# Sample scores of four pages in one block of TensorE, with six filler products where the second two pages stood

## The chip, the cores and the metric

The kernel runs on one core of one Trainium2 chip. The metric is the device time of one execution in microseconds, as the median of several runs. Lower is better. Before the change three runs gave 1346.77, 1349.92 and 1351.34 us, so the median is 1349.92 us.

## What is computed

One layer of a decoder for two groups of requests that share the weights: a prompt of 512 tokens and eight sample requests of four new tokens each, which read 4,096 cached tokens in pages of 128. The layer is a gated feed-forward half step, a mixer of two branches (an mLSTM and a multi-head attention over a low-rank latent), and a second feed-forward half step. The change concerns the attention of the sample requests, and touches the order in which the attention of the prompt stands around it:

```python
def mla_scores(q_lat, q_rope, ckv, krope):
    s = jnp.einsum('bthc,bsc->bhts', q_lat, ckv) + jnp.einsum('bthr,bsr->bhts', q_rope, krope)
    return s.astype(jnp.float32) * SM_SCALE

def mla_sample(q_lat, q_rope, ckv_past, kr_past, ckv_new, kr_new):
    s_past = mla_scores(q_lat, q_rope, ckv_past, kr_past)
    s_new = mla_scores(q_lat, q_rope, ckv_new, kr_new)
    ...
    p = jax.nn.softmax(jnp.concatenate([s_past, s_new], axis=-1), axis=-1).astype(ckv_new.dtype)
    return jnp.einsum('bhts,bsc->bthc', p[..., :P], ckv_past) + jnp.einsum('bhts,bsc->bthc', p[..., P:], ckv_new)
```

The prompt's attention (`mla_prompt`) has the same scores, over blocks of 128 queries with a causal mask, a softmax, and the sum over the latent rows.

## The kernel before

Every engine has a program of its own, written out by hand; engines wait for each other through counting semaphores. No scheduler moves anything: the order on an engine is the order in which its block calls its helpers. On TensorE (`pe`) that is the loop over the four pairs `p` of heads, and in it over heads `h`, at lines 1316 to 1342.

In this part TensorE runs three things in turn:

- the attention of the prompt for head `h`: `two_scores(h, 0)` and `two_scores(h, 2)` (lines 1214 and 1218) make the scores of query blocks 0, 1 and of 2, 3; `turn(h, i)` (line 1012) transposes the weights of block `i`; `values(h, i)` (line 1232) multiplies them with the latent rows;
- the attention of the samples. A step `m` takes four pages of 128 cached tokens for four requests at once. `sample_scores(m, qs)` makes the scores of the pages `qs`: for each page four products against the latent part (line 1254) and eight against the rotary part (line 1258), all with 32 columns of weights, so that the four requests lie side by side in the array. `sample_turn(m)` (line 1012, tile `prob`) transposes the weights, `sample_values(m)` (line 1286) multiplies them. A head `h` of the loop carries two such steps, `m0` and `m1`, 16 in all;
- `dense(n)`: the next `n` products of the combined input projection (line 1112), 128 by 128 weights and 272 columns each. They depend on little, and fill the time until the softmax of the other two is done on VectorE and ScalarE.

A product in float32 counts twice in the trace (two passes), so `two_scores` shows eight matmuls and a page of `sample_scores` 24.

VectorE (`dve`) runs, for a head, `highest(h, 0)`, `highest(h, 1)` (mask, row maximum), `sample_highest(m0)`, `normalise(h, 0)`, `highest(h, 2)`, `highest(h, 3)`, `normalise(h, 1)` (lines 2850 to 2858), and after these its share of 18 filler products. ScalarE runs `take` (copies a block of scores out of PSUM, line 1997), `expo` (line 2002) and `sample_exp` (line 2022) in a like order. `turn(h, i)` waits for `normalise(h, i)` by the semaphore `pr_ready`:

```python
            def turn(h, i):

                pe.wait_ge(pr_ready, 4 * h + i + 1)
```

A page of keys for the scores is loaded on the queue of SyncE (line 446) into one of two buffers, and the load for step `c` may start when the scores of step `c - 2` are done (`s_ready`).

Of the kernel before, what the change touches and what calls it, by code (L numbers as in the profile page):

```python
# [80 lines left out]
def step_of(c):  # L81
    return c + 1 + c // NCH
# [50 lines left out]
def layer(nc, xT, w_gu1, w_dn1, w_in, w_out, w_gu2, w_dn2, w_pair, w_uv, vecs_d, consts_d, c0, m0_d, pages_d,  # L133
# [5 lines left out]
    with ExitStack() as ctx:  # L139
# [422 lines left out]
        def _(sp):  # L562
            def weight_units(name, u, n):

                first, _, tiles, _, _ = STAGE[name]
                for j in range(n):
                    if not isinstance(u, int) or first + u + j >= 2:
                        sp.wait_ge(w_split, u + (first + j - 1))
                    src = weights[name][u + j][:, 0:tiles * P] if isinstance(u, int) else one(weights[name], u + j)
                    sp.dma_start(raw[:, j % 2, 0:tiles * P], src).then_inc(w_landed[j % 2], 16)  # L570
# [216 lines left out]
        def _(pe):  # L787
# [334 lines left out]
            def dense(n):  # L1122
                for _ in range(n):
                    next(feed, None)
# [70 lines left out]
            def next_query(h, late):  # L1195

                p = h // 2 + 1
                if p < HB // 2:
                    if h % 2 and late:
                        latent_queries(p)  # L1200
                    else:
                        query(p, 2 * (h % 2) + late)

            def two_scores(h, i):

                if i == 0:
                    pe.wait_ge(a_read, A.taken(f"ql{h // 2}1"))
                    pe.wait_ge(qr_ready, h // 2 + 1)
                    pe.wait_ge(kr_ready, 1)
                bs = []  # L1210
                for c in (i, i + 1):
                    n = (c + 1) * P
                    b = bank_a(f"sc{h}{c}")
                    nc.tensor.matmul(b[:, 0:n], ql[:, h % 2, c * P:n], ckvT[:, 0:n], start=True, stop=False)
                    bs.append((c, n, b))
                for c, n, b in bs:
                    g = slice(ROPE, P) if (h + c) % 2 else slice(0, ROPE)
                    nc.tensor.matmul(b[:, 0:n], (qr_turned if c % 2 else qr)[g, c * P:n], krT[g, 0:n],
                                     start=False, stop=True).then_inc(a_ready, 1)

            def turn(h, i):

                pe.wait_ge(pr_ready, 4 * h + i + 1)
                blocks(bank_a(f"tr{h}{i}"), [pr[:, PR_AT[i] + j * P:PR_AT[i] + (j + 1) * P] for j in range(i + 1)])\
                    .then_inc(a_ready, 1)

            def values(h, i):

                o = bank_v(f"o{h}") if i == 0 else V.bank(f"o{h}")
                pe.wait_ge(a_read, A.taken(f"tr{h}{i}"))  # L1230
                for j in range(i + 1):
                    ins = nc.tensor.matmul(o[:, i * P:(i + 1) * P], ckvtok[:, j, :], prT[:, i % 2, j * P:(j + 1) * P],
                                           start=j == 0, stop=j == i)
                if i == NT - 1:
                    ins.then_inc(v_ready, 1)

            def sample_scores(m, qs=(0,)):

                g, c = m // PER, m - m // PER - 1
                if qs[0] == 0 and m:  # L1240
                    pe.wait_ge(s_read, m)
                for q in qs:
                    if m % PER:
                        pe.wait_ge(key_landed[c % 2][q], 64 * (c // 2 + 1))
                    rows_of = [s_bank[j * HT_T:(j + 1) * HT_T, :] for j in range(4)]
                    if m % PER == 0:
                        for j, r in enumerate(rows_of):
                            nc.tensor.matmul(r[:, 0:NS], qlat_s[:, 4 * g + j, :], ckvT[:, SEQ:T], start=True, stop=False)
                        for j, r in enumerate(rows_of):
                            ins = nc.tensor.matmul(r[:, 0:NS], qrope_s[:, 0, 4 * g + j, :], krT[:, SEQ:T],  # L1250
                                                   start=False, stop=True)
                    else:
                        for j, r in enumerate(rows_of):
                            nc.tensor.matmul(r[:, q * PAGE:(q + 1) * PAGE], qlat_s[:, 4 * g + j, :],
                                             pg[c % 2][:, q, j, 0:PAGE], start=q == 0, stop=False)
                        for u in range(2):
                            for j, r in enumerate(rows_of):
                                ins = nc.tensor.matmul(r[:, q * PAGE + u * ROPE:q * PAGE + (u + 1) * ROPE],
                                                       qrope_s[:, u, 4 * g + j, :], pg[c % 2][:, q, j, PAGE:PAGE + ROPE],
                                                       start=False, stop=q == 3 and u == 1)  # L1260
                if m % PER == 0 or qs[-1] == 3:
                    ins.then_inc(s_ready, 1)

            def sample_turn(m):

                pe.wait_ge(s_read, m + 1)
                if m:
                    pe.wait_ge(o_read, o_filled(m) - 1)
                if m % PER == 0:
                    ins = nc.tensor.transpose(o_bank[0:NS, 0:P], prob[:, m % 2, 0:NS], ident)  # L1270
                else:
                    ins = blocks(o_bank, tiles_of(prob[:, m % 2, :]))
                ins.then_inc(turn_ready, 1)

            def sample_values(m):

                c = m - m // PER - 1
                pe.wait_ge(turn_read, m + 1)
                if m % PER == 0:
                    nc.tensor.matmul(o_bank[:, 0:P], probT[0:NS, m % 2, 0:P], ckvtok[0:NS, NT, :], start=True, stop=True)\  # L1280
                        .then_inc(o_ready, 1)
                    return
                for q in range(4):
                    pe.wait_ge(lat_landed[c % 2][q], 64 * (c // 2 + 1))
                    for j in range(4):
                        ins = nc.tensor.matmul(o_bank[j * HT_T:(j + 1) * HT_T, 0:P],
                                               probT[:, m % 2, q * P + j * HT_T:q * P + (j + 1) * HT_T],
                                               pg[c % 2][:, q, j, PAGE + ROPE:PGW], start=q == 0, stop=q == 3)
                    ins.then_inc(pg_used if q < 3 else o_ready, 1)

            def sample_new(m):

                sample_scores(m)
                dense(6)
                if m:
                    sample_finish(0)
                dense(6)
                sample_turn(m)
                dense(6)
                sample_values(m)  # L1300
# [14 lines left out]
            for p in range(HB // 2):  # L1315
                if p % 2 == 0:
                    sample_new(PER * (p // 2))
                for h in (2 * p, 2 * p + 1):
                    m0, m1 = step_of(2 * h), step_of(2 * h + 1)
                    sample_scores(m0, (0, 1))  # L1320
                    two_scores(h, 0)
                    sample_scores(m0, (2, 3))
                    two_scores(h, 2)
                    dense(18)
                    sample_turn(m0)
                    turn(h, 0)
                    turn(h, 1)
                    dense(13)
                    next_query(h, 0)
                    dense(13)  # L1330
                    sample_values(m0)
                    sample_scores(m1, (0, 1))
                    values(h, 0)
                    values(h, 1)
                    turn(h, 2)
                    sample_scores(m1, (2, 3))
                    turn(h, 3)
                    values(h, 2)
                    dense(18)
                    sample_turn(m1)  # L1340
                    values(h, 3)
                    dense(13)
                    next_query(h, 1)
                    dense(13)
                    sample_values(m1)
# [193 lines left out]
        def _(act):  # L1539
# [143 lines left out]
            def gate_up(name, norm):  # L1683

                u0, _, _, g0, _ = STAGE[name]
                q = GU_STAGE[name]
                forms = x_forms_hi(q)
# [1655 lines left out]
```

## Time and profile before

| | before |
|---|---|
| median of three runs | 1349.92 us (1346.77 to 1351.34) |
| span of the profiled execution | 1348.4 us |
| TensorE busy, of the span | 1312.0 us (97%) |
| VectorE busy, of the span | 946.7 us (70%) |
| ScalarE busy, of the span | 591.0 us (44%) |
| TensorE clock, share of full speed | 0.995 over the span |
| stretch of the loop over heads | 487.4 to 723.9 us |

For the profiled execution no time but its span is given; it lies 1.5 us, 0.1%, under the median, and inside the three runs. A matmul's row in the timeline begins when its stream begins; its end is modelled, so two matmuls in a row overlap, and what a matmul really occupies of the engine is the distance from its start to the next start. That distance, not the busy time, is what is read here. PEld is the loading of weights, which runs beside the matmul before it.

### The profile page before, as it was taken

To read this page: it belongs to the slowest core of one execution; us is meant where nothing else is said; L and a number is where in the kernel's file an instruction comes from. 1 tells how busy PE (TensorE), PEld (TensorE's weight loads), DVE (VectorE), ACT (ScalarE), POOL (GpSimd) and SP (SyncE) were. 2 spreads that over 40 slices of the span, in tenths; PEclk is the share of its full clock that TensorE was granted. 3 is DMA by queue.
4 is the path that set the end of the run, shared out by engine and by line. 5 is a ranking of instruction groups with operands and counts; after the bars stand their busy time and mean duration, and the time that the engine had idled before them with its cause. 6 is when DMAs were issued, how large, how long until landed. Compare 5 with 4: busy or idle time off the path is not lost. (4 is left out here: it accounts for less than half of the span.)

```text
span 1348.4 us, 30483 instructions
## 1 busy us (share of the span) xinstructions
PE 1312.0 (97%) x11641; PEld 1230.2 (91%) x11641; DVE 946.7 (70%) x1833; ACT 591.0 (44%) x1127; POOL 144.5 (11%) x275
## 2 busy tenths in 40 slices
PE   8999999999999999999999999989899999999997
PEld 8999999999989968878889888868899999999996
DVE  5999889984497544554554466665789998889456
ACT  5454555652355334444342332233554555555323
POOL 0000000000004005555551000000000000000000
PEclk9999999999999999999999999999999999999999
DMA  4233223322246627777676233224242322223322
GB/s 157 99 116 105 95 94 126 117 87 87 90 190 203 212 82 229 228 218 216 204 227 233 75 124 143 86 93 139 100 176 83 121 95 95 95 104 109 112 87 100
DMA packets 85978, 180.30 MB, mean 134 GB/s; under 512 B 12681, under 2 KB 47498, under 8 KB 83786
## 3 DMA queue, kind: packets, MB, share of 16 engines
q1 hardware_dynamic: 77642, 161.56, 35.8%
q0 software_dynamic: 8192, 16.79, 4.4%
q8 instruction: 93, 1.52, 0.5%
q14 instruction: 51, 0.42, 0.1%
HBM read 162.01 MB, written 16.30 MB: 132 GB/s over the span
## 5 line engine op out<-in xcount | busy, mean ns | idle before, releaser
L1035 PE MATMUL acc<-x_forms,pair_w 128*128 128x272 f32 x1728 | 273.1, 288 | 0.0
L1035 PEld LDWEIGHTS acc<-x_forms,pair_w 128*128 128x128 f32 x1728 | 244.3, 188 | 0.0
L1112 PE MATMUL acc<-x_hi,w_hi 128*128 128x272 f32 x656 | 199.5, 304 | 0.0
L1112 PE MATMUL acc<-x_hi,w_lo 128*128 128x272 f32 x656 | 191.7, 292 | 0.0
L1112 PE MATMUL acc<-x_lo,w_hi 128*128 128x272 f32 x656 | 191.6, 292 | 0.0
L2225 DVE TENSOR_TENSOR w_lo<-w_raw,w_hi 128x1024 fp32r<-128x1024 f32 (+1 forms) x92 | 108.2, 1176 | 100.7 <-ACT w_hi L1552 100.4
L457 POOL DMA_DIRECT2D pg<-in_lat x256 | 137.7, 538 | 198.4 <-issue 132.8
L1552 ACT ACTIVATE w_hi<-w_raw 128x1024 fp32r<-128x1024 f32 (+1 forms) x92 | 93.0, 1018 | 106.5 <-PE acc L1112 51.3
L1112 PEld LDWEIGHTS acc<-x_hi,w_hi 128*128 128x128 f32 x656 | 123.6, 188 | 9.5 <-issue 7.9
L1112 PEld LDWEIGHTS acc<-x_lo,w_hi 128*128 128x128 f32 x656 | 123.7, 188 | 5.2 <-issue 4.7
L1112 PEld LDWEIGHTS acc<-x_hi,w_lo 128*128 128x128 f32 x656 | 123.5, 188 | 3.6 <-issue 3.6
L1035 PE MATMUL acc<-x_r,pair_w 128*128 128x272 f32 x384 | 110.6, 288 | 0.0
L2330 DVE TENSOR_TENSOR pair_w<-w_pair,pair_w 128x512 fp32r<-128x512 f32 x128 | 88.2, 689 | 23.0 <-ACT pair_w L1653 19.7
L957 PE MATMUL acc<-h_hi,w_hi 128*128 128x272 f32 x448 | 97.2, 288 | 0.4 <-DVE w_lo L2225 0.4
L957 PE MATMUL acc<-h_hi,w_lo 128*128 128x272 f32 x448 | 96.7, 288 | 0.0
L957 PE MATMUL acc<-h_lo,w_hi 128*128 128x272 f32 x448 | 96.7, 287 | 0.0
L1653 ACT ACTIVATE pair_w<-w_pair 128x512 fp32r<-128x512 f32 x128 | 80.2, 628 | 35.3 <-PE acc L1035 23.3
L1653 ACT ACTIVATE pair_w<-pair_s 128x512 fp32r<-128x512 f32 x96 | 60.3, 632 | 72.6 <-DVE pair_s L2361 32.4
L1035 PE MATMUL bank_a<-x_forms,pair_w 128*128 128x272 f32 x576 | 80.4, 289 | 0.0
L1035 PEld LDWEIGHTS bank_a<-x_forms,pair_w 128*128 128x128 f32 x576 | 75.5, 188 | 0.0
L2696 DVE TENSOR_TENSOR gt<-acc,rpre 128x272 f32<-128x272 f32 x64 | 27.9, 437 | 64.0 <-PE acc L1112 63.9
L1035 PEld LDWEIGHTS acc<-x_r,pair_w 128*128 128x128 f32 x384 | 72.3, 188 | 0.0
(434 smaller groups left out, 2865.3 us busy)
## 6 DMA issues: line engine op xcount, KB each, us to landing
w_pair<-in_w_gu SPq DMA_DIRECT2D x68, 512.0 KB, 4.2
pg<-in_key_t SPq DMA_DIRECT2D x256, 96.0 KB, 2.5
w_raw<-in_w_in SPq DMA_DIRECT2D x44, 512.0 KB, 4.6
pg<-in_lat POOLq DMA_DIRECT2D x256, 64.0 KB, 2.7
w_raw<-in_w_dn SPq DMA_DIRECT2D x32, 448.0 KB, 3.4
w_raw<-in_w_gu SPq DMA_DIRECT2D x20, 512.0 KB, 3.4
block_raw<-in_w_dn SPq DMA_DIRECT2D x32, 256.0 KB, 3.6
x_mid<-x SPq DMA_DIRECT2D x2, 2176.0 KB, 8.8
```

Of the source, the lines that this page charges most:

```text
L457: eng.dma_start(pg[c % 2][:, q, j, PAGE + ROPE:PGW], one(lat, page_of(eng, c, q, j)))\
L957: ins = nc.tensor.matmul(acc[u // 2 % 2][:, a, 0:HT], w[:, u % 2, n * P:(n + 1) * P], v[:, k, HALF[a]], start=start and n == 0 and term == ...
L1035: ins = nc.tensor.matmul(bank, w[:, k * P:(k + 1) * P], v[:, k, :], start=start and k == 0 and term == 0, stop=k == KD // 2 - 1 and term == 2,
L1112: ins = nc.tensor.matmul(acc[0][:, a, 0:HT], w[:, i % 2, k * P:(k + 1) * P], v[:, k, a * HT:(a + 1) * HT], start=k == 0 and term == 0, sto ...
L1552: nc.scalar.activation(whi[:, slot, 0:tiles * P], raw[:, slot, 0:tiles * P], ACT.Copy)\
L1653: nc.scalar.activation(pair_weight_hi(s, n), pair_form(s, n), ACT.Copy).then_inc(pair_hi, 1)
L2225: nc.vector.tensor_tensor(wlo[:, slot, 0:tiles * P], raw[:, slot, 0:tiles * P], f32(whi[:, slot, 0:tiles * P]), ALU.subtract).then_inc(w_s ...
L2330: nc.vector.tensor_tensor(lo, pair_form(s, n), f32(hi), ALU.subtract).then_inc(pair_split, 1)
L2696: nc.vector.tensor_tensor(out, src, r, ALU.mult).then_inc(d_read, 1)
```

## The change

In the loop over heads, each step's scores of all four pages now stand in one block where the first two pages stood. Where the second two pages stood, six filler products stand, and the 18 that follow a little later become 12. The number of instructions on each engine is the same, and VectorE, ScalarE, GpSimd and SyncE keep their order instruction for instruction.

```diff
                 for h in (2 * p, 2 * p + 1):
                     m0, m1 = step_of(2 * h), step_of(2 * h + 1)
-                    sample_scores(m0, (0, 1))
+                    sample_scores(m0, range(4))
                     two_scores(h, 0)
-                    sample_scores(m0, (2, 3))
+                    dense(6)
                     two_scores(h, 2)
-                    dense(18)
+                    dense(12)
                     sample_turn(m0)
                     turn(h, 0)
                     turn(h, 1)
@@
                     next_query(h, 0)
                     dense(13)
                     sample_values(m0)
-                    sample_scores(m1, (0, 1))
+                    sample_scores(m1, range(4))
                     values(h, 0)
                     values(h, 1)
                     turn(h, 2)
-                    sample_scores(m1, (2, 3))
+                    dense(6)
                     turn(h, 3)
                     values(h, 2)
-                    dense(18)
+                    dense(12)
                     sample_turn(m1)
                     values(h, 3)
                     dense(13)
```

TensorE, the first step `m0` of the first head, before. L1254 and L1258 are a page of sample scores, L1214 and L1218 the prompt's scores, of blocks 0 and 1 first (128 and 256 columns), then of 2 and 3 (384 and 512):

```order
L1254 MATMUL acc<-pg_88,qlat_s 32x128 x4
L1258 MATMUL acc<-pg_88,qrope_s 32x64 x8
L1214 MATMUL bank_a<-ckvT,ql 128x128
L1214 MATMUL bank_a<-ckvT,ql 128x256
L1218 MATMUL bank_a<-krT,rt 128x128
L1218 MATMUL bank_a<-krT,qr_turned 128x256
L1254 MATMUL acc<-pg_88,qlat_s 32x128 x4
L1258 MATMUL acc<-pg_88,qrope_s 32x64 x8
L1254 MATMUL acc<-pg_88,qlat_s 32x128 x4
L1258 MATMUL acc<-pg_88,qrope_s 32x64 x8
L1214 MATMUL bank_a<-ckvT,ql 128x384
L1214 MATMUL bank_a<-ckvT,ql 128x512
```

The same place after the change; L1112 is a filler product, of which six stand here:

```order
L1254 MATMUL acc<-pg_88,qlat_s 32x128 x4
L1258 MATMUL acc<-pg_88,qrope_s 32x64 x8
L1214 MATMUL bank_a<-ckvT,ql 128x128
L1214 MATMUL bank_a<-ckvT,ql 128x256
L1218 MATMUL bank_a<-krT,rt 128x128
L1218 MATMUL bank_a<-krT,qr_turned 128x256
L1112 MATMUL acc<-x_hi,w_hi 128x272
L1112 MATMUL acc<-x_lo,w_hi 128x272
...
L1214 MATMUL bank_a<-ckvT,ql 128x384
L1214 MATMUL bank_a<-ckvT,ql 128x512
```

Four pages instead of two now stand ahead of the first `two_scores`, and six filler products instead of two pages stand between it and the second.

TensorE, the second step `m1` of the same head, before. L1232 is `values(h, 0)` and `values(h, 1)`, the L1012 rows are `turn(h, 2)` (three products) and `turn(h, 3)` (four):

```order
L1258 MATMUL acc<-pg_89,qrope_s 32x64 x8
L1232 MATMUL acc<-prT,ckvtok 128x128 x3
L1012 MATMUL bank_a<-consts,pr 128x128 x3
L1254 MATMUL acc<-pg_89,qlat_s 32x128 x4
L1258 MATMUL acc<-pg_89,qrope_s 32x64 x8
L1254 MATMUL acc<-pg_89,qlat_s 32x128 x4
L1258 MATMUL acc<-pg_89,qrope_s 32x64 x8
L1012 MATMUL bank_a<-consts,pr 128x128 x4
L1232 MATMUL acc<-prT,ckvtok 128x128 x3
```

The same place after the change:

```order
L1258 MATMUL acc<-pg_89,qrope_s 32x64 x8
L1232 MATMUL acc<-prT,ckvtok 128x128 x3
L1012 MATMUL bank_a<-consts,pr 128x128 x3
...
L1112 MATMUL acc<-x_lo,w_hi 128x272
L1112 MATMUL acc<-x_hi,w_lo 128x272
L1012 MATMUL bank_a<-consts,pr 128x128 x4
L1232 MATMUL acc<-prT,ckvtok 128x128 x3
```

The two pages between `turn(h, 2)` and `turn(h, 3)` have gone ahead of `values(h, 0)`, and six filler products, of which the first four are left out here, stand in their place.

## Rows read from the trace of the kernel before

**Rows 1.** Page, part 1: busy time (share of the span) and instructions of each engine.
```profile
PE 1312.0 (97%) x11641; PEld 1230.2 (91%) x11641; DVE 946.7 (70%) x1833; ACT 591.0 (44%) x1127; POOL 144.5 (11%) x275
```

**Rows 2.** Busy time (instructions) by engine, TensorE clock, DMA share, GB/s: loop over heads.
```profile
487.40:723.90 236.50, 235.57 (x3278) 193.82 (x3277) 116.88 (x314) 99.85 (x240) 120.40 (x224) 1.00 0.71 210
```

**Rows 3.** Timeline, TensorE, step m0 of head 1: start, length (us), engine, line, operation.
```profile
516.99 0.40 PE L1254 MATMUL acc<-pg,qlat_s 128*32 128x128 f32 x8
...
517.43 0.40 PE L1254 MATMUL acc<-pg,qlat_s 128*32 128x128 f32 x8
...
517.99 0.92 PE L1214 MATMUL bank_a<-ckvT,ql 128*128 128x128 f32 x4
...
519.16 0.38 PE L1218 MATMUL bank_a<-krT,qr_turned 64*128 64x256 f32 x1
519.47 0.42 PE L1254 MATMUL acc<-pg,qlat_s 128*32 128x128 f32 x8
...
520.49 1.77 PE L1214 MATMUL bank_a<-ckvT,ql 128*128 128x384 f32 x4
...
522.73 0.59 PE L1218 MATMUL bank_a<-krT,qr_turned 64*128 64x512 f32 x1
523.25 0.39 PE L1112 MATMUL acc<-x_lo,w_hi 128*128 128x272 f32 x1
523.49 0.28 PE L1112 MATMUL acc<-x_hi,w_lo 128*128 128x272 f32 x1
...
525.61 0.60 PE L1012 MATMUL acc<-consts,prob 128*128 128x128 f32 x4
526.05 0.74 PE L1012 MATMUL bank_a<-consts,pr 128*128 128x128 f32 x3
```

**Rows 4.** Timeline, ScalarE and VectorE, same step: take of block 2, normalise of block 1.
```profile
523.14 0.98 ACT L1997 ACTIVATE pr<-bank_a 128x384 f32<-128x384 f32 x2 [1.19 <-PE bank_a L1218]
...
525.94 0.35 DVE L2858 TENSOR_SCALAR pr<-pr,sst 128x256 f32<-128x256 f32 x1
```

**Rows 5.** Timeline, weight load of turn(1) in that step, with the idle time before it.
```profile
526.35 0.20 PEld L1012 LDWEIGHTS bank_a<-consts,pr 128*128 128x128 f32 x2 [0.27 <-DVE pr L2858]
```

**Rows 6.** Line L2858 (normalise) by itself: who waited for it (us in total, times).
```profile
  PEld bank_a L1012: 2.2, 8
```

**Rows 7.** Timeline, TensorE, step m1 of head 1, with the sample values ahead of it.
```profile
531.71 1.08 PE L1286 MATMUL acc<-pg,probT 128*32 128x128 f32 x32
532.61 0.40 PE L1254 MATMUL acc<-pg,qlat_s 128*32 128x128 f32 x8
...
533.61 0.94 PE L1232 MATMUL acc<-prT,ckvtok 128*128 128x128 f32 x6
534.38 0.49 PE L1012 MATMUL bank_a<-consts,pr 128*128 128x128 f32 x3
534.80 0.42 PE L1254 MATMUL acc<-pg,qlat_s 128*32 128x128 f32 x8
...
535.82 0.66 PE L1012 MATMUL bank_a<-consts,pr 128*128 128x128 f32 x4
536.32 0.83 PE L1232 MATMUL acc<-prT,ckvtok 128*128 128x128 f32 x6
536.91 0.37 PE L1112 MATMUL acc<-x_hi,w_hi 128*128 128x272 f32 x1
...
539.26 0.60 PE L1012 MATMUL acc<-consts,prob 128*128 128x128 f32 x4
```

**Rows 8.** Timeline, TensorE, head 1: a query product of 512 columns behind filler.
```profile
528.27 1.88 PE L1183 MATMUL bank_a<-cq,wp 128*128 128x512 f32 x4
```

**Rows 9.** Last step's key pages: issues, its last page's scores; page, part 6: to landing.
```profile
696.25 13.01 SPq L446 DMA_DIRECT2D pg<-in_key_t  x16
...
714.19 0.40 PE L1254 MATMUL acc<-pg,qlat_s 128*32 128x128 f32 x8
...
pg<-in_key_t SPq DMA_DIRECT2D x256, 96.0 KB, 2.5
```

## The prediction, made before the changed kernel ran

> **What bounds the kernel now.** I read the page first: TensorE is busy 97% of the span, no other engine over 70% [rows 1]. Then the table of stretches for the loop over heads, the only place that the diff touches: 235.57 of 236.50 us busy, at the full clock [rows 2]. So here TensorE bounds, and each 0.1 us that a step adds or loses on it is kept, 16 times over. But "busy" hides two things, since ends of matmuls are modelled. So I went on to the timeline and took distances from start to start, which show what a change of neighbours costs; and to the waits, which show who keeps TensorE waiting. There stands one entry that the page rounds away: the weight load of `turn(h, 1)` waits for `normalise(h, 1)` on VectorE, 2.2 us in 8 times, once in every head [rows 6], 0.27 us in the head shown [rows 5]. Of that, TensorE loses about 0.2: `turn(h, 0)` starts at 526.05 and `turn(h, 1)` at 526.35, 0.30 later, where four such products before it took 0.44, 0.11 each [rows 3, 5].
>
> That small wait is the main thing to see. The page counts TensorE as full, and yet one point in each head is set by another chain: second `two_scores` on TensorE, `take` of block 2 on ScalarE from 523.14, then VectorE's `highest(h, 2)`, `highest(h, 3)` and `normalise(h, 1)`, which ends at 525.94 + 0.35 = 526.29 [rows 4], and the load at 526.35 [rows 5]. From the start of `two_scores(h, 2)` at 520.49 [rows 3] that is 5.86 us. Nothing that TensorE does meanwhile shortens it.
>
> **Step m0: TensorE's own work.** All numbers from [rows 3] unless said.
> - A page in the middle of a block takes 517.43 - 516.99 = 0.44 us. The block of two pages that follows other sample products takes 1.00 (516.99 to 517.99), the one that stands alone 1.02 (519.47 to 520.49). Four pages in one block: 1.00 + 2 x 0.44 = 1.88, against 2.02 before. The block's exit is paid once.
> - First `two_scores`: 519.47 - 517.99 = 1.48, unchanged in length if its exit to filler costs what its exit to pages does. It does by bounds from the same rows: 512 columns stream in 0.43 us (four of them take 1.88 with a last one of 0.59, so 1.29 / 3 [rows 8]), 256 in 0.215. The last product before pages leaves 0.31 to the next start (519.16 to 519.47), 0.09 over its stream; the one before filler leaves 0.52 (522.73 to 523.25), also 0.09 over.
> - Six filler products: the first takes 0.24 (523.25 to 523.49), the others (525.61 - 523.49) / 17 = 0.125. Six: 0.24 + 5 x 0.125 = 0.86. The other twelve: 2.36 - 6 x 0.125 = 1.61.
> - Second `two_scores`: 523.25 - 520.49 = 2.76 behind pages. Its first four products have 1.18 us from first to fourth start (1.77 less the last one's length, which I take as the 0.59 of a 512-column product) for 384 + 384 + 512 columns, which stream in 1.075. So some 0.105 is the first load that cannot be hidden behind pages. A query product behind filler shows no such surplus [rows 8]. I take 2.76 - 0.105 = 2.655; the ends are 2.655 and 2.76, since no row has just this pair.
>
> TensorE alone from the step's start to `sample_turn`: before 525.61 - 516.99 = 8.62; after 1.88 + 1.48 + 0.86 + 2.655 + 1.61 = 8.485. A gain of 0.135.
>
> **Step m0: the chain.** But `two_scores(h, 2)` now starts at 1.88 + 1.48 + 0.86 = 4.22 us from the step's start instead of 520.49 - 516.99 = 3.50. It is 0.72 later, since four pages stand ahead of it and the six filler products take nearly what two pages took; 0.105 of this comes back inside it. So `normalise(h, 1)` ends 0.615 later, and `turn(h, 1)` with it: at 9.975 instead of 526.35 - 516.99 = 9.36. TensorE would be there at 8.485 + 0.44 + 0.11 = 9.03, and stands for about 0.95 us instead of 0.2. In place of a gain of 0.135 stands a loss of 0.615; it is bounded by 0.615 and 0.72 (nothing comes back).
>
> Who is queued behind that wait: on TensorE everything, the filler among it; on ScalarE and VectorE the rest of `expo`, `normalise` and the copies for the sample weights, whose takers (`sample_values(m0)`, `turn(h, 2)`) stand five to eight us later. What could be late next on the way: `sample_turn(m0)` needs `sample_exp`, which stands after both `take`s on ScalarE, but it is over before the chain. The first softmax chain moves by 0.88 with the first `two_scores` and keeps its VectorE work ahead of the second chain. I count nothing for these.
>
> **Step m1.** From [rows 7]. Before: 539.26 - 532.61 = 6.65. After: pages 1.00 + 0.88 = 1.88; values 0.77; `turn(h, 2)` and six filler products 3 x 0.11 + 6 x 0.125 = 1.08; `turn(h, 3)` 0.44, as four such products take behind filler [rows 3]; values 0.59; twelve filler 2.35 - 0.75 = 1.60. Sum 6.36, a gain of 0.29. I take 0.28, since starts behind filler scatter by some hundredths. Here two edges of a page block vanish (0.42 for three transposes that should take 0.33, and 0.14 in the block itself), and the edges to filler cost nearly nothing. No wait stands in these rows: `values(h, 2)` needs ScalarE's copy of `turn(h, 2)`, which loses some 0.4 us of room.
>
> **The sum.** 8 x 0.615 - 8 x 0.28 = 4.9 - 2.2 = **+2.7 us**. The profiled execution's own time is its span; it would go from 1348.4 to 1351.1. It lies 1.5 us under the median of the runs, and on the median I say 1349.9 + 2.7 = 1352.6.
>
> **Keys.** Pages 2 and 3 are wanted some 1.3 to 1.6 us earlier within a step (the last of m1 at 0.88 + 0.44 = 1.32 from its start, and now some 2.66). The tightest place is the last step: its 16 loads are issued until 696.25 + 13.01 = 709.3 and land by about 711.8 [rows 9]; the scores of its last page start at 714.19 and would want it at 712.9 plus what the loop has lost. The cover is about 1 us or more; if it goes, one step waits by the difference, once. I count nothing.
>
> **Rivals.**
> *TensorE's own sum decides* (faster). If the wait in [rows 6] did not grow, the gain would be 8 x (0.135 + 0.28) = 3.3 us: 1346.6. For it speaks a TensorE at 99.6% in this stretch; against it, that `normalise(h, 1)` ends 0.06 us ahead of the load in the head shown and the wait comes in all eight. Chance 0.10. The Trainium skill supports this rival: "TensorEngine Tiling (Array Packing)", section Key Properties, says that changing the tiling mode drains TensorE, so fewer changes between 32-column tiles and the full array should pay; the rows agree that an edge costs, about 0.2 us, but the rule is silent on who waits for the score.
> *The edges save nothing* (slower). The surplus at the pages' edges could belong to whatever comes next (a full-width weight load behind another kind of product) and appear again at the filler's edges. Place: behind `turn(h, 2)` and behind the first `two_scores`. Then m1 gains 0 and m0 loses 0.615 + 0.14 = 0.755: +6.0 us, 1355.9. It decides from the point where m1 gains under some 0.1 us. Against it: filler behind transposes and values in [rows 7] starts without a gap (values 0.59 for six products of 0.11). Chance 0.13.
> *Long runs of small products starve* (slower). The longest run now is 80 in a row, sample values then two pages, from 531.71 to 533.61: 28 ns each in the values, 21 in the pages [rows 7]; it becomes 128. If the 48 more ran at the values' rate, 28 instead of 18 ns (0.44 / 24), that were 0.46 us a step, +7.4 and more. Against it: the second page of a run is as quick as the first. Chance 0.05. The Trainium skill ("TensorE: Matmul & The Clock Gate", section "Wait — 56ns, not 53.3ns?") gives some 62 ns of sequencer time for a matmul when hardware decode is off; 18 ns for a product in this trace shows that it does not hold here.
> Keys too late, or the order not as written, get 0.02 together.
>
> **How the numbers follow.** The forecast has 0.70. 0.3% is 4 us, about what a measurement of this kernel can tell from no change. The forecast's +2.7 lies under that, with its bound of +3.5 (0.72 in place of 0.615) and the scatter of three runs (4.6 us end to end) reaching over it; of its 0.70 I give 0.61 to "same", 0.08 to slower, 0.01 to faster. The first rival adds 0.06 to same and 0.04 to faster, the second 0.02 to same and 0.11 to slower, the rest 0.01 and 0.06. Same 0.70, slower 0.25, faster 0.05. The range leaves out the first rival and the starving: from 1347.5, below the forecast by the scatter, to 1357.0, over the second rival.
>
> **What would show it.** In the profile after: weight loads of L1012 wait for L2858 eight times still, but 8 us in all instead of 2.2; from the step's start to `turn(h, 1)` 9.97 instead of 9.36; step m1 6.37 instead of 6.65; a block of four pages 1.88; `two_scores(h, 2)` 2.66. If the wait for L2858 stays near 2 us, the chain is wrong; if m1 is not shorter, the edges are.

## The result, and the profile after

The kernel after takes 1352.74 us as the median of 20 runs (1350.37 to 1355.71), the kernel before 1350.3 us in 20 runs beside them (1346.77 to 1352.59). The ratio is 1.0022, 95% interval 1.0014 to 1.003: slower by 2.4 us or about 0.2%. The interval does not reach 1, so the kernel after is slower, and all of it lies within the 0.3% that the prediction took as no change. The profiled execution went from 1348.4 to 1350.2 us.

Below are the span, and part 1 of the page of the kernel after (busy time, share and instructions of each engine), which answer to [rows 1]:

```profile
span 1350.2 us, 30483 instructions
PE 1314.0 (97%) x11641; PEld 1232.3 (91%) x11641; DVE 946.7 (70%) x1833; ACT 590.0 (44%) x1127; POOL 144.6 (11%) x275
```

The same instructions, and TensorE's share is still 97%. This page alone would say that nothing happened but 2 us more work. What changed shows in the timeline of TensorE in step `m0` of head 1, which answers to [rows 3] (start, length in us, engine, line, operation, idle time ahead of it):

```profile
515.80 0.40 PE L1254 MATMUL acc<-pg,qlat_s 128*32 128x128 f32 x8
...
517.68 0.92 PE L1214 MATMUL bank_a<-ckvT,ql 128*128 128x128 f32 x4
...
519.16 0.39 PE L1112 MATMUL acc<-x_lo,w_hi 128*128 128x272 f32 x1
...
520.03 1.67 PE L1214 MATMUL bank_a<-ckvT,ql 128*128 128x384 f32 x4
...
522.68 0.39 PE L1112 MATMUL acc<-x_lo,w_hi 128*128 128x272 f32 x1
...
524.45 0.66 PE L1012 MATMUL acc<-consts,prob 128*128 128x128 f32 x4
524.94 0.27 PE L1012 MATMUL bank_a<-consts,pr 128*128 128x128 f32 x1
525.79 0.44 PE L1012 MATMUL bank_a<-consts,pr 128*128 128x128 f32 x2 [0.57 <-DVE pr L2858]
```

Four pages take 517.68 - 515.80 = 1.88 us, `two_scores(h, 0)` 1.48, six filler products 0.87, `two_scores(h, 2)` 522.68 - 520.03 = 2.65. `two_scores(h, 2)` starts 4.23 us after the step's start instead of 3.50, and `turn(h, 1)` at 525.79 - 515.80 = 9.99 instead of 9.36. The mean over the eight heads is 9.99 against 9.38. `turn(h, 0)` to `turn(h, 1)` took 0.30 us before [rows 3, 5]; now it is 0.85, with the wait for `normalise(h, 1)` standing in TensorE's own row.

The other engines of this chain (answers to [rows 4, 5]): ScalarE's `take` of block 2, VectorE's `normalise(h, 1)`, the weight load of `turn(h, 1)`:

```profile
522.57 0.98 ACT L1997 ACTIVATE pr<-bank_a 128x384 f32<-128x384 f32 x2 [0.93 <-PE bank_a L1218]
...
525.38 0.35 DVE L2858 TENSOR_SCALAR pr<-pr,sst 128x256 f32<-128x256 f32 x1
...
525.78 0.20 PEld L1012 LDWEIGHTS bank_a<-consts,pr 128*128 128x128 f32 x2 [0.81 <-DVE pr L2858]
```

From the start of `two_scores(h, 2)` to `turn(h, 1)` it is 525.79 - 520.03 = 5.76 us, 0.10 less than before. The same 0.10 is gone from the first four products of `two_scores(h, 2)`, whose row is 1.67 us long instead of 1.77 [rows 3], now that they stand behind filler and not behind pages. The waits of the weight loads in the whole loop (us in total, times, longest), which answer to [rows 6]:

```profile
PEld bank_a L1012 <- DVE pr L2858: 6.5, 8, 0.8
...
PEld acc L1012 <- ACT prob L2022: 1.7, 8, 0.2
```

The second is `sample_turn(m0)`, which waits 0.2 us for the samples' weights in each head. That comes out of the same slack ahead of `turn(h, 1)`, and so moves nothing. The two together are 8.2 us.

In step `m1` of head 1 (answer to [rows 7]):

```profile
532.05 0.40 PE L1254 MATMUL acc<-pg,qlat_s 128*32 128x128 f32 x8
...
533.93 0.94 PE L1232 MATMUL acc<-prT,ckvtok 128*128 128x128 f32 x6
534.70 0.49 PE L1012 MATMUL bank_a<-consts,pr 128*128 128x128 f32 x3
534.95 0.37 PE L1112 MATMUL acc<-x_hi,w_hi 128*128 128x272 f32 x1
...
535.78 0.60 PE L1012 MATMUL bank_a<-consts,pr 128*128 128x128 f32 x4
536.22 0.83 PE L1232 MATMUL acc<-prT,ckvtok 128*128 128x128 f32 x6
...
538.39 0.60 PE L1012 MATMUL acc<-consts,prob 128*128 128x128 f32 x4
```

The step takes 538.39 - 532.05 = 6.34 us instead of 6.65; the mean over the eight heads is 6.35 instead of 6.64. The block of four pages takes 1.88 instead of 1.00 + 1.02, 0.14 less. The three products of `turn(h, 2)` take 0.25 up to the filler, where up to a page they took 0.42. The four of `turn(h, 3)` take 0.44 behind filler instead of 0.50 behind a page. The six filler products give 0.08 of this back: they take 0.83, where six in the middle of filler take 0.75.

By the trace the loop, from its first product of L1280 to its last of L1305, takes 241.55 us instead of 238.99: +2.56. By the means, eight heads at +0.605 and -0.29 are +2.5.

### The profile page after: what moved, and what is told of

It is laid out like the page before. It is cut to its first block and busy times, and to the rows that moved or that the text cites. A ratio compares the mean times of both kernels' runs of the same rounds, so it can differ in the third digit from the quotient of the medians.

```text
span 1350.2 us, 30483 instructions
## 1 busy us (share of the span) xinstructions
PE 1314.0 (97%) x11641; PEld 1232.3 (91%) x11641; DVE 946.7 (70%) x1833; ACT 590.0 (44%) x1127; POOL 144.6 (11%) x275
## 5 line engine op out<-in xcount | busy, mean ns | idle before, releaser
L1112 PE MATMUL acc<-x_hi,w_hi 128*128 128x272 f32 x656 | 200.0, 305 | 0.0
L1112 PE MATMUL acc<-x_hi,w_lo 128*128 128x272 f32 x656 | 192.2, 293 | 0.0
L1112 PE MATMUL acc<-x_lo,w_hi 128*128 128x272 f32 x656 | 192.1, 293 | 0.0
L1112 PEld LDWEIGHTS acc<-x_hi,w_hi 128*128 128x128 f32 x656 | 123.6, 188 | 10.5 <-issue 8.9
L1112 PEld LDWEIGHTS acc<-x_lo,w_hi 128*128 128x128 f32 x656 | 123.7, 188 | 6.2 <-issue 5.7
L1112 PEld LDWEIGHTS acc<-x_hi,w_lo 128*128 128x128 f32 x656 | 123.5, 188 | 4.3 <-issue 4.3
```

The lines of the kernel that those rows point to most:

```text
L1112: ins = nc.tensor.matmul(acc[0][:, a, 0:HT], w[:, i % 2, k * P:(k + 1) * P], v[:, k, a * HT:(a + 1) * HT], start=k == 0 and term == 0, sto ...
```

## The experiments

Runs of one kernel lie some 5 us or more apart from end to end. The stretch ahead of the loop, the same program in all ten kernels of this document, took between 484.2 and 488.4 us in their profiled executions. So sizes are read from the trace here, per head or as the length of the loop (as above: 238.99 us before, 241.55 after); times and ratios to the kernel before stand beside them. The theory is that of the prediction: `m0` loses by the chain through ScalarE and VectorE, `m1` gains by vanished edges. The rivals are that edges save nothing, or that something else delays `turn(h, 1)`.

### The two steps apart

Only `m1` in the new order (diff against the kernel after):

```
-                    sample_scores(m0, range(4))
+                    sample_scores(m0, (0, 1))
                     two_scores(h, 0)
-                    dense(6)
+                    sample_scores(m0, (2, 3))
                     two_scores(h, 2)
-                    dense(12)
+                    dense(18)
```

> Only the second step m1 of each head has its four pages in one block; m0 stands as before. Chain theory (m1 gains at the page edges, m0 loses by the softmax chain behind the second two_scores): m1 goes from 6.64 to 6.35 us, 8 x 0.285 = 2.3 us faster than before, 1348.0, and the weight load of L1012 waits for L2858 as before, 2.2 us in 8. Rival (edges save nothing, the loss is spread over both steps): no change or slower, 1350 to 1351.5.

Measured: 1347.02 us (11 runs), ratio 0.9981 (0.9968 to 0.9993). The loop takes 237.15 us, 1.84 less than before. `turn(h, 1)` stands at 9.38 as before. Its weight loads:

```profile
PEld bank_a L1012 <- DVE pr L2858: 2.1, 8, 0.3
...
PEld acc L1254 <- DMA pg<-in_key_t: 0.5, 1, 0.5
```

The edges are worth (1.84 + 0.5) / 8 = 0.3 us a step; the 0.5 is what one step lost in waiting for its pages of keys, which before never happened. So the gain is there, and the next bound shows itself at once. The Trainium skill ("TensorEngine Tiling (Array Packing)", section Key Properties) has a change of the tiling mode drain TensorE; this run agrees that an edge costs, about 0.14 us in the block itself and as much again, in sum, in the `turn` products and the filler behind it (the rows of `m1` above). That the cost is a drain, no row names.

Only `m0` in the new order:

```
-                    sample_scores(m1, range(4))
+                    sample_scores(m1, (0, 1))
...
-                    dense(6)
+                    sample_scores(m1, (2, 3))
...
-                    dense(12)
+                    dense(18)
```

> Only the first step m0 of each head has its four pages in one block; m1 stands as before. Chain theory: each head loses 0.62 us, 4.9 us slower than before, 1355.2, with the waits before turn(1) as in the changed kernel (6.5 us on the weight load for L2858, 1.7 us for L2022). Rival (each step loses about the same, 2.4 us over 16 steps): 1.2 us slower, 1351.5.

Measured: 1355.33 us (5 runs), ratio 1.0035 (1.0022 to 1.0048). The loop takes 243.86 us, 4.87 more than before, 0.61 a head; `turn(h, 1)` stands at 9.99. The two parts add up: 4.87 - 1.84 = 3.03, or 2.53 without the 0.5 us of keys, against +2.56 with both.

### The chain made longer

TensorE's program is that of the kernel after; VectorE adds the mask a second time for block 2 in `highest`, which changes no result:

```
+                if i == 2:
+                    link(nc.vector.tensor_tensor(d, d, mask_qk, ALU.add))
```

> The changed kernel with one more VectorE operation in highest(h, 2): the mask is added a second time to block 2 (128x128, 0.29 us with its hand-over 0.32), on the chain from the second two_scores to turn(1). TensorE's program is that of the changed kernel. Chain theory: every head ends 0.32 later, 8 x 0.32 = 2.6 us over the changed kernel, 1355.3. Rival (TensorE's own order decides, VectorE has room): no change against the changed kernel, 1352.7.

Measured: 1354.42 us (5 runs), ratio 1.0034 (1.0021 to 1.0047). Weight loads in the loop (lines are two further down here):

```profile
PEld bank_a L1012 <- DVE pr L2860: 9.0, 8, 1.1
```

`turn(h, 1)` moves from 9.99 to 10.31, by 0.325 in each head; the loop is longer by 2.59 us, 8 x 0.325 = 2.6. One short instruction on an engine that is busy 70% of the span goes into the time in full. That shows that the chain sets this point.

### The chain started earlier

The six filler products go from ahead of `two_scores(h, 2)` to behind it, in `m0` alone; no instruction is added or left out:

```
                     two_scores(h, 0)
-                    dense(6)
                     two_scores(h, 2)
-                    dense(12)
+                    dense(18)
```

> The changed kernel with the six filler products of m0 taken from between the two two_scores and put behind the second (0 + 18 in place of 6 + 12). Chain theory: the second two_scores starts at about 3.6 us from the step's start (1.88 + 1.48, and some 0.25 until ScalarE has emptied its bank) instead of 4.23, so turn(1) comes at 3.6 + 5.86 = 9.46 instead of 9.99: 8 x 0.53 = 4.2 us faster than the changed kernel, 1348.5. Rival (where the six filler products stand does not matter, only how many stand ahead of turn(1)): no change against the changed kernel, 1352.7.

Measured: 1347.46 us (11 runs), ratio 0.9986 (0.9972 to 1.0). `turn(h, 1)` stands at 9.45 and the loop takes 237.29 us, 4.26 less than after: 8 x 0.54 = 4.3. Its waits (lines are one further up):

```profile
PEld bank_a L1214 <- ACT pr L1996: 4.4, 8, 0.6
...
PEld bank_a L1012 <- DVE pr L2857: 2.1, 8, 0.3
```

The wait for `normalise(h, 1)` is back at the size of before. A new one stands ahead of `two_scores(h, 2)`, 0.55 us of its weight load in each head: ScalarE has not emptied the PSUM bank that it writes. TensorE itself loses less, since the load would else have run beside the products before it. In head 1:

```profile
515.85 0.92 PE L1214 MATMUL bank_a<-ckvT,ql 128*128 128x128 f32 x4
...
517.55 1.77 PE L1214 MATMUL bank_a<-ckvT,ql 128*128 128x384 f32 x4
```

From start to start it is 517.55 - 515.85 = 1.70 us, and `two_scores(h, 0)` takes 1.48 of them. So the six products, 0.87 us, were not needed there, and only about 0.22 us of work is free in that place.

### The wait filled

If TensorE stands for 0.85 us, filler from behind can stand ahead of `turn(h, 1)`. In the kernel before, three products (diff against it):

```
-                    dense(18)
+                    dense(21)
...
                     next_query(h, 0)
-                    dense(13)
+                    dense(10)
```

> The kernel before with its block order, and three filler products of m0 moved from behind turn(1) to ahead of sample_turn (18 + 13 become 21 + 10). Chain theory: the old wait of 0.2 us for normalise(h, 1) in each head is covered, 8 x 0.2 = 1.6 us faster than before, 1348.7, and L1012 does not wait for L2858 any more. Rival (that wait costs TensorE nothing): 1350.3.

Measured: 1348.19 us (11 runs), ratio 0.9985 (0.9972 to 0.9998); the loop takes 237.00 us, 1.99 less. The wait of L1012 is gone from the list. In the timeline of head 1, `turn(h, 0)` and `turn(h, 1)` stand in one row now:

```profile
523.46 0.49 PE L1012 MATMUL bank_a<-consts,pr 128*128 128x128 f32 x3
```

Its length is 0.49 where it was 0.74 in [rows 3]. So the small wait that the page rounds away did cost 0.25 us a head.

In the kernel after, nine products:

```
-                    dense(12)
+                    dense(21)
                     sample_turn(m0)
                     turn(h, 0)
                     turn(h, 1)
...
-                    dense(13)
+                    dense(4)
```

> The changed kernel, with nine filler products of m0 moved from behind turn(1) to ahead of sample_turn: 6 + 21 + 4 in place of 6 + 12 + 13 (9 x 0.125 = 1.13 us, the wait is 0.17 + 0.74 = 0.91). Nothing else differs. Chain theory: the wait is covered, TensorE's own sum counts: m0 0.135 shorter than before and without the old wait of 0.2, m1 0.285 shorter: 8 x 0.62 = 5.0 us faster than before, 1345.3; L1012 waits for L2858 under 0.3 us in all. Rival (another wait takes its place, such as ScalarE's sample weights for sample_turn, or later turns, or the eviction of the filler): between 1348 and 1353.

Measured: 1350.71 us (12 runs), ratio 1.0009 (0.9999 to 1.0018). A miss: the loop takes 239.83 us, only 1.72 less than after. The wait of L1012 for L2858 is gone, and `turn(h, 1)` stands at 10.17 in seven of the eight heads, which is where TensorE's own work with nine more products of 0.125 us puts it (9.03 + 1.13 = 10.16). But other waits came. Waits of the weight loads in the loop; then TensorE in the last step, and in head 1:

```profile
PEld bank_a L1183 <- issue: 6.2, 24, 0.3
PEld acc L1254 <- DMA pg<-in_key_t: 3.1, 1, 3.1
```

```profile
711.44 0.42 PE L1254 MATMUL acc<-pg,qlat_s 128*32 128x128 f32 x8 [2.93 <-DMA pg<-in_key_t]
```

```profile
524.58 0.36 PE L1112 MATMUL acc<-x_hi,w_hi 128*128 128x272 f32 x1 [0.75 <-DVE gt L2696]
```

- *Keys, 3.1 us, once.* The last step's last page lands too late.
- *An eviction, 1.0 us, in head 1.* A filler product starts a new bank there, and must wait until VectorE has emptied the bank; that stands behind `normalise(h, 1)` in VectorE's program. The 21 products take 3.75 us instead of 2.74, and `turn(h, 1)` of this head stands at 11.17.
- *The query, 1.7 us in all.* The first row: waits at the query product L1183 were 4.3 us in 18 in the kernel after, 6.2 in 24 here. In each of the six heads that have a next query, the query product behind the four filler products starts some 0.40 us after the last of them (in head 1 at 526.33, after 525.92), 0.28 more than in the kernel after; the one that still has 13 ahead of it starts as early as there, 0.13 after the last. The row names no releaser ("issue"). With four filler products ahead of it instead of 13, it follows soon on `turn`, whose bank ScalarE has yet to copy. That reason is read from the program; no row names it.

Nine products less behind `turn(h, 1)`, and 0.18 us more ahead of it, should have given 8 x (1.125 - 0.18) = 7.6 us. It gave 1.72, so 5.9 are missing; the three make 3.1 + 1.0 + 1.7 = 5.8. The recorded rival, another wait in its place and 1348 to 1353 us, is what came.

### A mixture of both

Three products between the two `two_scores` (0.48 us, of which the bank leaves about 0.22 free), 20 behind, 8 behind the query:

```
-                    dense(6)
+                    dense(3)
                     two_scores(h, 2)
-                    dense(12)
+                    dense(20)
...
                     next_query(h, 0)
-                    dense(13)
+                    dense(8)
```

> The changed kernel with the filler of m0 as 3 + 20 + 13 + 8 in place of 6 + 12 + 13 + 13 (23 ahead of turn(1), under the 24 after which a filler product needs the last half unit evicted; the query keeps its 13 ahead of it). Chain theory: turn(1) at 1.88 + 1.48 + 0.49 + 5.76 = 9.61 with 5 x 0.125 us more filler ahead of it, so m0 0.375 shorter than before and m1 0.285: 8 x 0.66 = 5.3 us faster than before, 1345.0, if nothing else is late. Second theory, from the run with 6 + 21 + 4: the loads of the last step's key pages on SyncE's queue then end too late and TensorE waits 2 to 3 us for them once: 1347 to 1348.

Measured: 1346.64 us (11 runs), ratio 0.9969 (0.9957 to 0.9981). `turn(h, 1)` stands at 9.66 with five more filler products ahead of it; the waits for L2858 and for the eviction are not there, and those at L1183 are back at 4.3 us in 18. The time lies between the two recorded forecasts, and the trace shows the wait of the second, for keys. The profiled execution took 1349.75 us, 3.1 more than the median; in it the loop takes 238.41 us, and its last step 4.8 us more than the others, which is more than the wait alone (the last section has the rest). What the wait costs in the other executions, no row shows. TensorE in the last step, and the loads on SyncE's queue:

```profile
708.91 0.66 PE L1254 MATMUL acc<-pg,qlat_s 128*32 128x128 f32 x8 [3.04 <-DMA pg<-in_key_t]
```

```profile
691.71 14.27 SPq L446 DMA_DIRECT2D pg<-in_key_t  x16
```

The 16 loads of the last step hold the queue for 14.27 us, 0.89 each, and end at 705.98. TensorE had got faster than its pages are issued. The DMA instruction itself is only a part of the 0.89 us, 0.33 in the median; another 0.27 goes into reading the page's number from its table. For the 16 loads (shortest, median and longest in ns, then the first and last start):

```profile
L439 SPq TENSOR_LOAD <-ptab x16: 264/272/682, 690.8 to 705.2; - x16
...
L446 SPq DMA_DIRECT2D pg<-in_key_t x16: 332/333/1492, 691.7 to 705.6; - x16
```

The last run takes that away. The fourth page of the last two steps, eight loads, is issued by ScalarE instead, behind its copy for `turn(h, 1)` and behind its copy for `sample_turn(m1)`:

```
-                            for q in range(4):
+                            for q in range(3 if c + 4 >= NG * NCH else 4):
...
+            def late_keys(c):
+
+                if NG * NCH - 2 <= c < NG * NCH:
+                    act.wait_ge(ptab_bounded, 1)
+                    act.wait_ge(s_ready, step_of(c - 2) + 1)
+                    key_pages(act, c, 3)
...
                     turned(h, 1)
+                    late_keys(2 * h + 2)
...
                     sample_turned(m1)
+                    late_keys(2 * h + 3)
```

> The kernel with filler 3 + 20 + 13 + 8, with the loads of the fourth key page of the last two steps (eight loads in all) issued from ScalarE's queue instead of SyncE's, so that SyncE is through some 3.3 us earlier with each of the two steps. If the key pages are what takes the gain back: no wait of L1254 for them, 1345.0, 5.3 us faster than before. Rival (ScalarE's issues delay its copies, or another wait comes): 1347 or more.

Measured: 1344.93 us (5 runs, 1342.82 to 1345.98), ratio 0.9951 (0.9936 to 0.9966). The loop takes 234.82 us, 4.17 less than before. Against the run ahead of it that is 3.6 us less in the loop, but 1.7 between the medians: the profiled execution of that run lay 3.1 us over its median. Issues of keys on the two queues, and the waits of the weight loads:

```profile
687.12 9.78 SPq L446 DMA_DIRECT2D pg<-in_key_t  x12
...
686.07 3.14 ACTq L446 DMA_DIRECT2D pg<-in_key_t  x4
```

```profile
PEld acc L1286 <- DMA pg<-in_lat: 1.3, 1, 1.3
```

The wait for keys is gone; next is a page of latent rows, 1.3 us. The Trainium skill ("DMA: Bandwidth & Descriptors", section "Issuing engines are not separate DMA queues") says that issuing on several engines saves only the sequencer's time to start a transfer, "which is usually small relative to the DMA itself". The first half agrees: the queue's time is what was saved. For one load the second half agrees too, 0.33 us of the DMA instruction beside 2.5 us to landing [rows 9]. It does not help here, since 16 loads in a row, each with the reading of its page's number, hold one queue for 14.27 us, and that was the bound. This version's interval lies below 1, and that of the kernel after lies above it.

## Why the prediction came out right

**The chain in m0** (0.615 a head predicted): 0.605 in the trace, 0.61 with `m0` alone. The three steps under it held: four pages 1.88, `two_scores(h, 2)` 2.65 (the prediction chose 2.655 between 2.655 and 2.76), start of `two_scores(h, 2)` 4.22 predicted and 4.23 seen. The longer chain and the earlier start moved the loop by 8 times what they moved `turn(h, 1)`.

**The edges in m1** (0.28 a step predicted): 0.31 in the head shown and 0.29 in the mean of the eight; by the loop with `m1` alone 1.84 / 8 = 0.23, or 0.29 with the half microsecond of keys put back.

**The sum** (+2.7): +2.56 in the loop, +2.4 between the medians, +1.8 between the two profiled spans. The last differs because the stretch ahead of the loop was 1.5 us shorter in the profiled execution of the kernel after, and the one behind it 0.7 us longer; the diff touches neither. That the median forecast, 1352.6, lies 0.1 us from the measured 1352.74 is in part luck: the base that it started from, three runs, was 0.4 us lower than the 20 runs give, and the step was forecast 0.3 us too large.

**Waits.** Predicted was 8 us at L1012 for L2858. It is 6.5, and 1.7 in front of `sample_turn(m0)`, of which the prediction said that it would not wait. TensorE's own work reaches `sample_turn` at 8.485, and it starts at 524.45 - 515.80 = 8.65. The sum was right because this wait lies inside the slack of the later one. That step was wrong at no price.

**Keys.** "About 1 us or more" of cover, counted as nothing: right for this change, which delays the loop. The cover was as thin as it looked, though. With `m1` alone, 0.5 of the 2.3 us gained at the edges went into keys, and with more filler moved, 3 us. The forecast for the filled wait missed by counting these, the eviction and the delay of the query at nothing; its rival had named the eviction, but not the keys or the query.

**The rivals.** TensorE's own sum would have needed `turn(h, 1)` to come earlier; it came 0.61 later. That edges save nothing is refuted by `m1` alone. Long runs of small products do not starve: the 128 in a row ahead of `values(h, 0)` have their four pages in 533.93 - 532.05 = 1.88 us, which is what the pages of the shorter runs before add up to, 1.00 + 2 x 0.44.

## What to carry to other kernels

When work is merged into one block to save edges, ask what starts later because the block now stands ahead of it: here 0.14 us was saved on an engine that is "full", and 0.61 was lost since a chain over two other engines started later. A wait of 0.2 us that a page rounds away (97% busy) tells where such a chain ends; look for it among the weight loads, and measure from start to start. Put filler behind the start of a chain, not ahead of it, up to the next limit (here the bank, which leaves about 0.2 us free), and after every wait that is removed look which resource is next: here the eviction, the delay of the query and the queue that issues the keys, each 1 to 3 us.

## What the runs showed of the hardware

Nearly the same wait cost more in one run than in another: the last step was 4.8 us longer in the mixture of both, and 3.2 in the run with nine products. The granted clock fell behind the first. Stretches of the mixture of both (us; busy time and instructions of PE, PEld, DVE, ACT, POOL; granted TensorE clock; DMA share; GB/s), ahead of the wait for keys, in it, behind it; then the stretch behind the wait in the run with nine products:

```profile
700.00:705.80 5.80, 5.80 (x133) 5.53 (x131) 4.09 (x11) 3.19 (x7) 3.50 (x7) 1.00 0.69 198
705.80:709.20 3.40, 0.35 (x14) 0.28 (x12) 0.00 (x0) 0.00 (x0) 2.03 (x4) 0.95 0.67 196
709.20:713.00 3.80, 3.80 (x40) 3.61 (x33) 0.85 (x2) 0.75 (x3) 1.71 (x4) 0.59 0.90 265
```

```profile
712.10:716.00 3.90, 3.90 (x34) 3.90 (x35) 0.91 (x3) 1.83 (x5) 2.14 (x4) 1.00 0.96 355
```

Behind a wait of 3.04 us the granted clock was 0.59 in the mean over the next 3.8 us, mostly the lower of its two levels (1.2 GHz), and six products of the values took 1.44 us instead of 0.77 [rows 7]. Behind a wait of 2.93 us it stayed at the upper one (2.4 GHz). Why the one and not the other, two profiled executions don't settle.
